# Decay differences of a chunked state-space scan, moved from VectorE to ScalarE

**Trace summary.** The page is one execution under the profiler, slowest core; times in us unless marked ns, Lnnn a source line. Parts: engine busy times, 40 slices in busy tenths (PEclk is TensorE's granted clock), DMA queues, the critical chain, the costliest instruction groups (busy, mean ns, idle before and its releaser), DMA issues. The chain is left out here.

```text
span 2307.8 us, 28962 instructions
## 1 busy us (share of the span) xinstructions
PE 2040.1 (88%) x9337; PEld 1603.3 (69%) x9337; DVE 1575.9 (68%) x1829; ACT 940.0 (41%) x1195; POOL 576.3 (25%) x383
## 2 busy tenths in 40 slices
PE   4879889988997999789999998967999999999980
PEld 1548668766876787568788886855777777777760
DVE  3746874686577567837522225457999999999975
ACT  2313231322223122312411113125888888888851
POOL 2210430142024104400000000002554444445531
PEclk8899999999999999999999999968999999999995
DMA  7451412221222123131222223227799987999956
GB/s 266 162 168 46 69 35 65 60 51 46 65 55 49 51 63 57 35 118 42 59 67 68 57 55 130 101 89 300 285 382 386 386 312 277 351 387 389 387 223 237
DMA packets 221584, 371.17 MB, mean 161 GB/s; under 512 B 12598, under 2 KB 153078, under 8 KB 221494
## 3 DMA queue, kind: packets, MB, share of 16 engines
q1 hardware_dynamic: 173334, 299.93, 37.2%
q0 software_dynamic: 14736, 53.26, 6.0%
q10 hardware_dynamic: 33426, 16.82, 4.3%
HBM read 338.23 MB, written 31.74 MB: 160 GB/s over the span
## 5 line engine op out<-in xcount | busy, mean ns | idle before, releaser
L1817 DVE TENSOR_TENSOR p_w_lo<-p_raw,p_w_hi 128x1024 fp32r<-128x1024 f32 x420 | 557.8, 1392 | 4.5 <-ACT p_w_hi L1759 3.6
L1759 ACT ACTIVATE p_w_hi<-p_raw 128x1024 fp32r<-128x1024 f32 x420 | 445.9, 1064 | 133.3 <-PE p_g L103 91.5
L101 PE MATMUL p_pair<-p_hT_hi,p_w_hi 128*128 128x512 f32 x1024 | 417.3, 408 | 15.2 <-POOL p_w_lo L591 11.4
L103 PE MATMUL p_pair<-p_hT_hi,p_w_lo 128*128 128x512 f32 x1024 | 401.8, 392 | 0.0
L102 PE MATMUL p_pair<-p_hT_lo,p_w_hi 128*128 128x512 f32 x1024 | 401.6, 392 | 0.0
L101 PEld LDWEIGHTS p_pair<-p_hT_hi,p_w_hi 128*128 128x128 f32 x1024 | 194.4, 190 | 62.6 <-issue 24.1
L102 PEld LDWEIGHTS p_pair<-p_hT_lo,p_w_hi 128*128 128x128 f32 x1024 | 194.2, 190 | 45.0 <-issue 6.7
L103 PEld LDWEIGHTS p_pair<-p_hT_hi,p_w_lo 128*128 128x128 f32 x1024 | 193.7, 189 | 41.6
L1721 POOL TENSOR_TENSOR p_yb<-p_yb,p_g 128x1024 f32<-128x1024 f32 x35 | 117.8, 3365 | 128.3 <-ACT p_yb L1779 128.3
L1100 DVE TENSOR_TENSOR p_w_lo<-p_raw,p_w_hi 128x1024 fp32r<-128x1024 f32 x36 | 44.1, 1225 | 153.8 <-ACT p_w_hi L1043 153.6
L604 POOL TENSOR_TENSOR p_x_dec<-p_x_dt,p_gs 128x512 f32<-128x512 f32 x28 | 29.2, 1043 | 458.5 <-DVE p_x_dt L758 458.5
(11 more groups left out here) (361 smaller groups left out, 3971.6 us busy)
## 6 DMA issues: line engine op xcount, KB each, us to landing
p_raw<-in_w SPq DMA_DIRECT2D x384, 512.0 KB, 6.6
p_raw<-in_w_in SPq DMA_DIRECT2D x64, 512.0 KB, 4.1
p_ada<-in_ada_w SPq DMA_DIRECT2D x24, 1024.0 KB, 7.4
p_seg<-acs_rows ACTq DMA_DIRECT2D x32, 512.0 KB, 8.7
p_x<-in_x SPq DMA_DIRECT2D x16, 512.0 KB, 8.2
p_raw<-in_w_branch_ssd SPq DMA_DIRECT2D x16, 512.0 KB, 3.7
p_y<-y_rows SPq DMA_DIRECT2D x16, 512.0 KB, 6.8
acc_ssd<-p_acc SPq DMA_DIRECT2D x8, 512.0 KB, 2.6
```

Of the source, the lines that this page charges most:

```text
L101: pe.matmul(out, hi, rhs_hi, start=start, stop=False)
L103: return pe.matmul(out, lo, rhs_hi, start=False, stop=stop)
L1759: act.activation(w_hi[:, split_slot(i)], raw[:, slot], ACT.Copy).then_inc(hi_made, 1)
L1817: dve.tensor_tensor(w_lo[:, split_slot(i)], raw[:, raw_slot(i)], w_hi[:, split_slot(i)].bitcast(F32), ALU.subtract).then_inc(lo_made, 1)
```

**Starting point.**

| What | Before |
|---|---|
| Median time (lowest to highest) | 2306.27 us (2305.73 to 2306.41) |
| Span of the profiled execution | 2307.8 us |
| TensorE matmul busy | 2040.1 us, 88% |
| VectorE busy | 1575.9 us, 68% |
| ScalarE busy | 940.0 us, 41% |
| Differences on VectorE (L744) | 87.0 us in 256 instructions |
| VectorE idle before them | 38.6 us, of which 38.5 for the load |
| TensorE idle for the state (L879 after L782) | 43.2 us, 22 times |

**Reference program.**

```python
A_cs = jnp.cumsum(A, axis=-1)
seg = A_cs[..., :, None] - A_cs[..., None, :]
L = jnp.exp(jnp.where(mask, seg, -jnp.inf))
CB = jnp.einsum('bclgn,bcsgn->bgcls', Cc, Bc)
Y_diag = jnp.einsum('bgrcls,bcsgrp->bclgrp', L * CB[:, :, None], X)
decay_states = jnp.exp(A_cs[..., -1:] - A_cs)
states = jnp.einsum('bclgn,bgrcl,bclgrp->bcgrpn', Bc, decay_states, X)
...
return carry * dec[..., None, None] + st, carry
```

**Patch.** ScalarE makes the differences, as relu(own decay - decay), and its exponential then has scale -1. It does so for chunk c + 1 at the end of its turn for chunk c. The load of chunk c + 1 stands behind the copies of `b_tok` and of the y of the chunk before. VectorE no longer has `segments`.

```diff
+                def segments(c):
+
+                    act.wait_ge(seg_in[c % 2], 16 * (g * (TT // 2) + c // 2 + 1))
+                    for h in range(GH):
+                        ins = act.activation(seg[:, c % 2, h, :], seg[:, c % 2, h, :], ACT.Relu, scale=-1.0,
+                                             bias=gs[:, 0, c, h:h + 1])
+                    ins.then_inc(seg_made, 1)
+                    act.wait_ge(seg_made, g * TT + c + 1)
+                    act.activation(seg[:, c % 2], seg[:, c % 2], ACT.Exp, scale=-1.0).then_inc(exp_made, 1)
+
...
+                act.wait_ge(gs_in, 16 * (g + 1))
+                segments(0)
                 for c in range(TT):
-                    if 0 < c < TT - 1:
-                        load_seg(c + 1)
-                    act.wait_ge(seg_made, g * TT + c + 1)
-                    act.activation(seg[:, c % 2], seg[:, c % 2], ACT.Exp).then_inc(exp_made, 1)
                     act.wait_ge(cbm_made, g * TT + c + 1)
                     act.activation(b_tok[:], ps_cb[:, P:2 * P], ACT.Copy).then_inc(bt_made, 1)
                     if c:
                         y_out(c - 1)
+                    if 0 < c < TT - 1:
+                        load_seg(c + 1)
                     for j, b in z_ready[c]:
                         z_half(j, b)
+                    if c + 1 < TT:
+                        segments(c + 1)
                 y_out(TT - 1)
...
-                def segments(c):
-
-                    dve.wait_ge(seg_in[c % 2], 16 * (g * (TT // 2) + c // 2 + 1))
-                    for h in range(GH):
-                        ins = dve.tensor_scalar(seg[:, c % 2, h, :], seg[:, c % 2, h, :], g_acs[:, c, h:h + 1], 0.0,
-                                                ALU.subtract, ALU.min)
-                    ins.then_inc(seg_made, 1)
-
...
-                segments(0)
                 for c in range(TT):
...
-                    if c + 1 < TT:
-                        segments(c + 1)
```

More of the change, by code:

```diff
@@ L720, in _ @@
                 link(dve.tensor_scalar(gp[:], gp[:], 0.5, None, ALU.mult))
-                g_acs, g_dt, g_exp = gs[:, 0], gs[:, 1], gs[:, 3]
+                g_dt, g_exp = gs[:, 1], gs[:, 3]
                 lo(1)
```

**Outcome.** Change in run time: +1.8%.

| What | Before | After |
|---|---|---|
| Median time (lowest to highest) | 2306.34 us (2305.73 to 2309.48) | 2350.07 us (2338.87 to 2351.51) |
| Ratio of after to before, 95% interval | | 1.0177 (1.0155 to 1.0199) |
| Span of the profiled execution | 2307.8 us | 2349.9 us |
| Product of chunk 0 to product of chunk 7, sum of the four groups | 283.4 us | 324.8 us |
| ScalarE idle for the load ahead of the differences | none | 170.4 us |

What follows compares the result with a forecast made beforehand. The kernel was taken as bound by a loop between chunks, not TensorE alone; turns of 12.7 us instead of 10.1 add 13 us a group, 53 in four. Less a little for shorter landings: 2356 us, between 2330 and 2374.

Steps and rivals of the forecast that it cites:

- The series in each turn: ScalarE's turns from chunk 2 on: copies, load, rectifications and exponential run serially, 12.6 to 13.1 us, about 12.7, against 10.1.
- The sum: Chunk loops: five turns of 12.7 us put chunk 7 at 314.8 instead of 301.56, 13 us a group, 53 in four.
- The eight rectifications: ScalarE's differences in each turn: eight of 128x128 at 0.28 us or less, 1.7 to 2.2 us together.
- The 2 us of the product: Estimated time of the product before chunk 2's scores are ready, added after the load and 3.1 us.
- no load can start before the last exponential is done: ScalarE's stream from chunk 2 on: each load waits for the exponential before it, making a serial chain of 12.6 to 13.1 us.
- 1.06, 0.28 and 0.59 us: Terms of ScalarE's serial turn: the exponential 1.06 us, the b_tok copy 0.28 us and the y copy 0.59 us.
- its scores were to be ready at about 251.3: Chunk 2, first group: load issued at about 237.2 instead of 232.88, plus 9.0, 3.1 and the product's 2 us.
- The other side: Chunk loops: with the turn under 10.1 us, VectorE's 1.66 us a chunk returns, about 2270 us; faster by over 0.2%: chance 0.04.

**Why the prediction was right.**

The forecast was 2356 us, between 2330 and 2374, slower with a chance of 0.93; measured were 2350.07 us, 1.0177 (1.0155 to 1.0199) of the kernel before.

**The main cause.** The change did two things: it moved the differences from VectorE to ScalarE, and it put the load of a chunk's decays into the same turn of ScalarE's loop that waits for it. The second caused the loss. With the differences on ScalarE and the load issued one chunk ahead again, the kernel took 2261.95 us, 0.979 of before; with the differences left on VectorE and only the load put late, 2436.49 us, 1.054 of before. With both, as in the change, it is 1.018. The move of the work is a gain, of 50 us with the early load (the kernel before took 2311.98 us on that chip); the late load costs 88 us on top of it (2350.07 - 2261.95, some 6 us more as the kernel before took 2306.34 us beside the change). Where the differences stay on VectorE the late load costs more, 125 us.

**The series in each turn.** The prediction held that the load, the differences and the exponential stand one after the other in each turn from chunk 2 on, and summed them to about 12.7 us a turn against 10.1. The products of chunks 2 and 7 of the first group start at 249.39 and 310.30, which is 12.2 us a turn. Over the four groups it is 12.05 us: 8.84 from the load's issue to its differences, 2.45 of differences, 0.25 to the next issue and 0.5 of waits for the transposed y. That the landing is a link was shown by loading half the heads and leaving out the decays of the other four: 3.7 us less landing in 24 turns took 90.4 us out of the chunk loops. That the differences are a link was shown by making them 1.3 us shorter a turn, with one rectification for all eight heads and the own decays of seven left out, which took out 22.4 us.

**The sum.** It gave 13 us a group, 53 in four. The starts of the last product moved from 298.96 to 310.30 in the first group, 11.3 us, and all four chunk loops became 41.4 us longer. Several terms were off. The eight rectifications took 2.45 us, not 1.7 to 2.2: one, with a bias for each partition, took a median of 387 ns, not the 277 ns of the plain copy of that shape. The 2 us of the product stood on no row; it took a median of 1.97 us in the kernel before and of 1.23 us in the kernel after. And the step that "no load can start before the last exponential is done" failed. A load is issued as soon as the waits ahead of it in ScalarE's stream are met, at 248.45, while the exponential runs from 248.24 to 249.30 and both copies that stand ahead of the load in the program have yet to start. So 1.06, 0.28 and 0.59 us, 1.93 in all, were counted into turns that don't hold them. Only where the transposed y was late, at 7 of 20 places, did the load wait for more. That the landing and the differences stand in series was right; the exponential is no link of it, as the next load is issued while it runs. But that 12.7 us came so near to the measured 12.05 is in part luck: the 1.93 us too much were partly offset by rectifications that took longer, the 0.25 us to the next issue and the waits for y. Chunk 2 is luck of the same kind: its scores were to be ready at about 251.3, and their use starts at 251.21, though the load was issued 1.4 us earlier (235.78, not 237.2) and took 1.0 us longer to its differences (9.98, not 9.0). With the load ahead of both copies the kernel took 2333.89 us, 14.3 us less in the chunk loops.

**What the prediction did not see.** TensorE's clock. After 4.34 us of idleness it was granted 0.50 of full speed between 252 and 256 us, and the scores times x took 3.51 instead of 2.00 us; that makes the transposed y late, and with it the next load. TensorE's matmuls were busy for 2079.8 instead of 2040.1 us, nearly the whole loss, which makes the clock look like the cause. For the most part it isn't. Filling the idle time with ten matmuls raised the granted clock of the chunk loops from 0.81 to 0.89 up to 0.90 to 1.00, and the time fell by only 8.5 us, 12 by the ratios (5.6 us in the chunk loops). The clock reaches the turn through the waits of the load for the transposed y, and those came to 10.6 us of the 41.4 us in the trace; with the fill they fell to 2.8. The idleness itself comes from the late load: with the load a chunk ahead the granted clock was 1.00 in all four chunk loops.

**The other side.** The prediction named, as the way to a faster kernel, a load that lands sooner or runs under other work, and put that at about 2270 us. The mechanism is real: it is what the kernel with the load a chunk ahead does, at 2261.95 us. In the kernel as changed nothing lets it happen, as the load and its wait stand in one turn.

**What to carry to other kernels.**

When an operation moves to the engine that also issues the load it needs, look where the wait for that load stands in the engine's stream against the issue of the next one. Two buffers are worth little if the stream waits for load c + 1 before it can issue load c + 2. Issue the next load ahead of the wait for the present one, and judge the move of the work only after that: here the same move was 1.8% slower with the one order and 2.1% faster with the other.

**What the runs showed of the hardware.**

- A DMA issue on ScalarE's queue overtakes activations ahead of it in the program once their waits are met: issued at 248.45, with the `b_tok` copy ahead of it starting at 249.20. A wait that is not met holds it back: where the transposed y was late, it was issued with the y copy (260.05 and 260.01). The Trainium skill, "Perfetto Trace Analysis", section "Per-engine timelines", says that the sequencer pushes an activation into a wait queue and is then ready for the next instruction; the trace agrees.
- A rectification of 128x128 with a bias for each partition took 387 ns, a copy of that shape without one 277 ns (medians; the two differ in their function and source as well). Eight in a row took 2.45 us, one of 128x1024 1.15 us. The Trainium skill, "ScalarE: Activation LUTs", section "What ACT_TABLE_LOAD costs", gives about 280 ns + 0.833 ns for each element of a row for an activation whose bias is read for each partition. By it 128 elements take an estimated 387 ns, which the trace matches.
- The load of 512 KB landed in 8.5 us and that of 256 KB in 4.8 us (medians), while the DMA engines were busy for 0.23 to 0.31 of the chunk loops with the one and 0.17 to 0.19 with the other: the landing shrank with the size although the engines were far from full.
- The changed kernel's times spread over 2338.87 to 2351.51 us, those of before over 2305.73 to 2309.48. What makes the spread was not tried.
